# Hybrid decoder step on eight cores: embedding units moved to the front, k and v interleaved by input piece

## The chip, the cores and the metric

One Trainium2 chip, all 8 of its cores, one launch. The metric is the device time of one execution in microseconds, taken from the slowest core. Each core has a matrix engine (TensorE, PE in the rows), a vector engine (DVE), a scalar engine (ACT), GpSimd (POOL) and SyncE (SP), which here only starts transfers and waits. Lower is better.

## What is computed

One layer of a decoder. The batch is one prompt of 1024 positions and 8 samples of 4 positions, and the model width is 1024. All arithmetic is float32. Cut to what matters:

```python
h = rmsnorm(x, g_mix_norm)
z = h @ w_in                                     # 1024 -> 2304 columns
q, k, v, b_gate, c_gate, hc = split(z)           # 512 | 128 | 128 | 512 | 512 | 512
q, k = rope(rmsnorm(q)), rope(rmsnorm(k))
u = c_gate * hc
o_attn = windowed attention of q, k, v           # window 128, sinks; samples use a cache
o_conv = b_gate * conv3(past_conv ++ u)          # depthwise, width 3
x = x + concat(rmsnorm(o_attn), rmsnorm(o_conv)) @ w_o
x = x + square(relu(rmsnorm(x) @ w_up)) @ w_down         # 1024 -> 4096 -> 1024
x = x + sigmoid(rmsnorm(x) @ w_ple_gate) * (p @ w_ple)   # p: 256 columns
```

The last product, `p @ w_ple`, depends on nothing else in the layer: only on the input p and a weight of 1 MB. The new keys and values and the last two conv inputs are outputs too.

## The kernel before

Each core computes its own 128 prompt positions and one sample's 4 positions (132 columns), and recomputes k and v for the 128 positions ahead of its own, so k and v have 260 columns. Activations lie transposed: a tile is 128 features by positions. Every core reads all the weights itself.

All products are written as a list of **units** (`plan_units`, L59). A unit is one output tile of 128 features, made from 8 weight tiles of 128 x 128 (2 for the embedding units "p", 4 for the two halves "oc" and "oa" of the output projection, 32 for "dn"). Its name is a kind and a number. The order before is: k, v, q0 to q3, then c, h and b four times over, then p0 to p7, oc0 to oc7, oa0 to oa7, up0 to up31, dn0 to dn7, gt0 to gt7. A unit accumulates in one of three PSUM banks in turn, and the unit three places further on cannot begin before DVE has taken the result out.

The weights lie in memory as one stream of **chunks** of 512 KB in the order of use, two chunks (a pair, 1 MB) to a transfer. SBUF holds a ring of 12 pairs. SP issues the transfers in order on one queue (L288 to L305): first the chunk of k in two halves with the four pieces of x between them, then the chunk of v, then the pairs; behind pair 1 comes `const_in`, behind pair 2 `attn_in`, `smp_in` and the conv state (512 runs of 8 bytes, straight into `u`), behind pair 3 the input p. From pair 12 on a transfer waits until the chunks that it overwrites are used. The chunk of c0 and of h0 are pair 3, so the start of c0 is gated by that pair; the weights of p are one pair in the middle of the stream.

Everything that is not a product of the stream is a **step** with a name. `PE_AT` says behind which unit TensorE does its part of a step, `SIDE_AT` ahead of which unit's result DVE, ACT and POOL do theirs; each engine runs its list strictly in order. The steps that matter here:

- norm0 (PE L335, ACT L483, DVE L659): the sum of squares of x over all features, its root and reciprocal; nothing can be taken out of PSUM before it. The squares are ACT's (L477), their sums DVE's (L639, L642), and the gains h = x * g DVE's (L635).
- sums_k (PE L344): sum of squares of k for its norm, reading what ACT squares at L486.
- sums_q (PE L348, L350), then rope_q on DVE (L650, L696), then scores (PE L327, L368).
- pt (PE L382, L387): transposes of the probabilities, copied out by ACT (L523).
- sum_c (DVE L756), normc (PE L411, ACT L539): the norm of the conv group. oc_sum needs the squares (ACT L549) of all four b units.
- TensorE multiplies ones by ones 9 times ahead of everything (L449).

Of the kernel before, what the change touches and what calls it, by code (L numbers as in the profile page):

```python
# [53 lines left out]
X_PIECES = [slice(k, k + 2) for k in range(0, KT, 2)]  # L54
# [4 lines left out]
def plan_units():  # L59

    def whole(kind, n, c):
        return kind, n, [(c, k, k) for k in range(KT)]
# [7 lines left out]
    per = KT // PT_  # L70
    units += [("p", n, [(c + n // per, (n % per) * PT_ + k, k) for k in range(PT_)]) for n in range(KT)]
    c += KT // per
    for kind in ("oc", "oa"):
        units += [(kind, n, [(c + n // 2, (n % 2) * CT + k, k) for k in range(CT)]) for n in range(KT)]
        c += KT // 2
    units += [whole("up", n, c + n) for n in range(FT)]
    c += FT
    units += [("dn", n, [(c + n * FT // KT + k // KT, k % KT, k) for k in range(FT)]) for n in range(KT)]
    c += FT
    gate = [whole("gt", n, c + n) for n in range(KT)]  # L80
    units += [("early", n, tiles[:-1]) for _, n, tiles in gate[:EARLY]]
    units += [(kind, n, tiles[-1:] if n < EARLY else tiles) for kind, n, tiles in gate]
    return units, c + KT
# [4 lines left out]
UNIT = {name: u for u, name in enumerate((kind, n) for kind, n, _ in UNITS if kind != "early")}  # L88
# [4 lines left out]
for kind, n, tiles in UNITS:  # L93
    for i, (c, _, _) in enumerate(tiles):
        if i == len(tiles) - 1 or tiles[i + 1][0] != c:
# [5 lines left out]
WARM_UP = 9  # L101
# [10 lines left out]
SIDE_AT = {"norm0": ("k", 0), "norm_k": ("q", 2), "vt": ("q", 3), "gain_q": ("c", 0), "rope_k": ("q", 3), "norm_q": ("b", 0),  # L112
# [13 lines left out]
def layer(nc, ins, outs):  # L126
    ctx = ExitStack()
    with ctx:
# [16 lines left out]
        vec = place("vec", [P, NV])  # L145
# [30 lines left out]
        attn_in = place("attn_in", [P, 2 * WIN + 2 * QT + WIN + P])  # L176
        smp_in = place("smp_in", [16, WIN + SMP + NKV])
        p = place("p", [P, PT_, NM])
# [36 lines left out]
        mask, nsink, ck, cv = columns(attn_in, 2 * WIN, 2 * QT, WIN, P)  # L215
# [7 lines left out]
        vec_landed, const_landed, attn_landed, p_landed = map(sem, "vec_landed const_landed attn_landed p_landed".split())  # L223
        w_landed = [sem(f"w_landed{s}") for s in range(RING)]
        first_landed = [sem("first_landed0"), sem("first_landed1")]
# [60 lines left out]
        def _(sp):  # L286

            for i, ks in enumerate(X_PIECES):  # L288
                if i % 2 == 0:
                    half = slice(i // 2 * CHUNK // 2, (i // 2 + 1) * CHUNK // 2)  # L290
                    sp.dma_start(weights[:, 0, 0, half], ins["w"][0, :, 0, half]).then_inc(first_landed[i // 2], 16)  # L291
                sp.dma_start(x[:, ks, :], ins["x_t"][:, ks, :]).then_inc(x_landed[i], 16)  # L292
            sp.dma_start(weights[:, 0, 1, :], ins["w"][0, :, 1, :]).then_inc(w_landed[0], 16)  # L293

            small = {1: [(const_in[:, :], "const", const_landed)],
                     2: [(attn_in[:, :], "attn", attn_landed), (smp_in[:, :], "smp", attn_landed),
                         (u[:, :, 2 + OWN:4 + OWN], "state", attn_landed)],
                     3: [(p[:, :, :], "p_t", p_landed)]}
            for pair in range(1, CHUNKS // 2):
# [11 lines left out]
            sp.wait_ge(u_made, 2 * CT)  # L311
# [9 lines left out]
        def _(pe):  # L321
# [9 lines left out]
            def step(name):  # L331
                if name == "norm0":
                    pe.wait_ge(set_up, 1)
                    pe.wait_ge(x_summed, 3)
# [17 lines left out]
                if name == "scores":  # L352
                    pe.wait_ge(attn_landed, 16 * 3)
# [65 lines left out]
            def operand(kind, k):  # L419
# [7 lines left out]
                return {"p": p, "oc": mix_c, "oa": mix_a, "up": x1g, "dn": sq, "early": x2g, "gt": x2g}[kind][:, k, :]  # L427
# [532 lines left out]
```

## Time and profile before

| what | us |
|---|---|
| median of three runs | 216.12 (213.85 to 217.85) |
| profiled execution, span of the slowest core (core 0) | 212.4 |
| spans of cores 1 to 7 | 210.4, 211.4, 210.0, 210.8, 210.6, 210.2, 211.5 |
| TensorE busy on core 0 | 202.3 (95%) |
| DVE, ACT, POOL busy | 83.6, 37.1, 24.7 |
| moved by DMA | 55.67 MB, mean 262 GB/s |

The span runs from the first to the last instruction of one core. The profiled execution's own time is given by its span alone; the three times listed are 1.5 to 5.5 us above that span, which is the launch around it and the scatter of the runs. The chain of waits gives each piece of the work that ended last in order of time. In the rows of a timeline, what stands in brackets is how long the engine had been idle before, and what released it. A float32 product of one tile shows as two records.

### The profile page before, as it was taken

What the parts mean: (1) busy time and instruction counts of PE and PEld (TensorE: products, weight loads), DVE (VectorE), ACT (ScalarE), POOL (GpSimd) and SP (SyncE); (2) the same over time, 40 slices, a digit from 0 to 9 for tenths busy, and PEclk for the clock granted to TensorE, in tenths of its full rate; (3) what the DMA queues carried; (4) which work ended last, traced back from release to release, by engine and by line L of the source; (5) the groups of instructions that cost most, each with busy time, mean ns of one, the idle gap of its engine ahead of it and who ended that gap; (6) DMA issues with size and microseconds to landing.
All of it is one profiled execution on the core that took longest, in us unless ns stands there. A gap on an engine that the chain in (4) does not pass through costs nothing.

```text
span 212.4 us, 4075 instructions; the slowest of 8 cores (210.0 to 212.4 us)
## 1 busy us (share of the span) xinstructions
PE 202.3 (95%) x1703; PEld 197.1 (93%) x1703; DVE 83.6 (39%) x255; ACT 37.1 (17%) x90; POOL 24.7 (12%) x64
## 2 busy tenths in 40 slices
PE   7199999999999999999999999999999999999993
PEld 7179999899979999999999999999999999999993
DVE  0294487798774773233333333411110110011563
ACT  2224010369662140000000000000000000000421
POOL 0000012222202584000000000000101110111000
PEclk9759999999999999999999999999999999999999
DMA  5998999999999999999999999999988940000011
GB/s 73 300 375 273 322 323 341 343 346 339 341 346 332 338 344 336 346 341 321 339 335 322 352 339 332 329 289 343 267 333 270 267 181 3 0 0 3 13 51 40
DMA packets 10866, 55.67 MB, mean 262 GB/s; under 512 B 1840, under 2 KB 3264, under 8 KB 4576
## 3 DMA queue, kind: packets, MB, share of 16 engines
q1 hardware_dynamic: 10704, 55.39, 78.9%
q8 instruction: 13, 0.21, 0.4%
q10 hardware_dynamic: 144, 0.02, 0.1%
q14 instruction: 5, 0.04, 0.1%
HBM read 54.46 MB, written 1.08 MB: 261 GB/s over the span
## 4 chain that ended last, share of the span: by engine, by line
PE 84%; DMA 8%; SPq 4%; DVE 1%; issue 1%; ACT 0%
PE banks L462 80%; DMA weights<-in_w 8%; SPq L292 2%; SPq L305 1%; PE banks L368 1%; PE banks L396 1%; PE banks L382 1%; SPq L303 1%; DVE oc_sum L756 0%; SPq L291 0%; PE banks L348 0%; PE banks L327 0%; SPq L293 0%; DVE emb L798 0%; PE banks L402 0%
## 5 line engine op out<-in xcount | busy, mean ns | idle before, releaser
L462 PE MATMUL banks<-x1g,weights 128*128 128x132 f32 x512 | 57.9, 276 | 0.0
L462 PE MATMUL banks<-sq,weights 128*128 128x132 f32 x512 | 57.8, 276 | 0.0
L462 PEld LDWEIGHTS banks<-x1g,weights 128*128 128x128 f32 x512 | 57.8, 190 | 0.0
L462 PEld LDWEIGHTS banks<-sq,weights 128*128 128x128 f32 x512 | 57.7, 190 | 0.0
L462 PE MATMUL banks<-h,weights 128*128 128x134 f32 (+2 forms) x288 | 40.1, 300 | 4.8 <-DVE h L635 4.7
L462 PEld LDWEIGHTS banks<-h,weights 128*128 128x128 f32 x288 | 37.4, 196 | 7.0 <-issue 5.1
L823 DVE TENSOR_SCALAR relu<-banks 128x132 f32<-128x132 f32 x32 | 9.4, 295 | 37.9 <-PE banks L462 37.9
L558 ACT ACTIVATE x2g<-x,vec 128x132 f32<-128x132 f32 x8 | 3.2, 405 | 112.2 <-DVE x L829 112.2
L827 DVE TENSOR_TENSOR t_scaled<-banks,rvar 128x132 f32<-128x132 f32 x8 | 2.4, 295 | 51.4 <-PE banks L462 51.4
L462 PE MATMUL banks<-x2g,weights 128*128 128x132 f32 x128 | 14.7, 276 | 0.0
L462 PEld LDWEIGHTS banks<-x2g,weights 128*128 128x128 f32 x128 | 14.6, 190 | 0.0
L619 POOL TENSOR_TENSOR norm_new<-x 128x132 f32<-128x132 f32 x14 | 5.9, 420 | 45.3 <-DVE x L829 44.2
L825 DVE TENSOR_TENSOR sq<-relu 128x132 f32<-128x132 f32 x32 | 9.4, 295 | 1.1
L616 POOL TENSOR_TENSOR norm_sum<-x 128x132 f32<-128x132 f32 x2 | 0.8, 406 | 63.6 <-DVE x L829 62.6
L462 PE MATMUL banks<-mix_c,weights 128*128 128x132 f32 x64 | 7.8, 278 | 0.0
L462 PEld LDWEIGHTS banks<-mix_c,weights 128*128 128x128 f32 x64 | 7.4, 190 | 0.0
L462 PE MATMUL banks<-mix_a,weights 128*128 128x132 f32 x64 | 7.4, 276 | 0.0
L462 PEld LDWEIGHTS banks<-mix_a,weights 128*128 128x128 f32 x64 | 7.3, 190 | 0.0
L621 POOL TENSOR_TENSOR norm_sum<-norm_sum,norm_new 128x132 f32<-128x132 f32 x14 | 6.7, 476 | 1.1
L635 DVE TENSOR_SCALAR h<-x,vec 128x260 f32<-128x260 f32 x8 | 2.4, 345 | 9.2 <-DMA x<-in_x_t 9.2
L510 ACT ACTIVATE s_m<-s_m,stat 128x256 f32<-128x256 f32 x8 | 4.7, 593 | 1.8 <-DVE stat L726 1.8
L608 POOL TENSOR_TENSOR x<-t_scaled,x 128x132 f32<-128x132 f32 x8 | 3.7, 465 | 11.3 <-DVE t_scaled L815 11.3
(146 smaller groups left out, 142.2 us busy)
## 6 DMA issues: line engine op xcount, KB each, us to landing
weights<-in_w SPq DMA_DIRECT2D x49, 1024.0 KB, 16.3
x<-in_x_t SPq DMA_DIRECT2D x4, 260.0 KB, 8.0
out_y_t<-x SPq DMA_DIRECT2D x8, 66.0 KB, 1.6
weights<-in_w SPq DMA_DIRECT2D x2, 256.0 KB, 7.8
weights<-in_w SPq DMA_DIRECT2D x1, 512.0 KB, 7.6
const_in<-in_const SPq DMA_DIRECT2D x1, 388.0 KB, 10.3
out_u_t<-u SPq DMA_DIRECT2D x1, 272.0 KB, 5.7
attn_in<-in_attn SPq DMA_DIRECT2D x1, 260.0 KB, 10.7
```

The lines of the kernel that those rows point to most:

```text
L292: sp.dma_start(x[:, ks, :], ins["x_t"][:, ks, :]).then_inc(x_landed[i], 16)
L303: sp.dma_start(weights[:, pair % RING, :, :], ins["w"][pair]).then_inc(w_landed[pair % RING], 16)
L462: e = pe.matmul(bank, chunk(c)[:, t * P:(t + 1) * P], operand(kind, k), start=(i == 0 and not goes_on), stop=(last and kind != "early"))
L510: act.activation(s_m[:, j, i % 2, :], s_m[:, j, i % 2, :], ACT.Exp, bias=stat[:, nm, i:i + 1], scale=stat[:, rq, i:i + 1], accum_out=stat[ ...
L558: act.activation(x2g[:, n, :], x2[:, n, :], ACT.Copy, scale=vec[:, V_PLE + n:V_PLE + n + 1])\
L608: pool.tensor_tensor(x1[:, n, :], t_scaled[:, n % 2, :], x[:, n, MAIN], ALU.add).then_inc(xr_made, 1)
L619: pool.tensor_tensor(norm_new[:, n % 2, :], src[:, n, :], src[:, n, :], ALU.mult).then_inc(squared, 1)
L621: pool.tensor_tensor(norm_sum[:, :], norm_sum[:, :], norm_new[:, n % 2, :], ALU.add).then_inc(sums, 1)
L635: dve.tensor_scalar(h[:, k, :], x[:, k, :], vec[:, V_MIX + k:V_MIX + k + 1], None, ALU.mult).then_inc(h_made, 1)
L823: dve.tensor_scalar(relu[:, n % 2, :], out, 0.0, None, ALU.max).then_inc(free, 1)
L825: dve.tensor_tensor(sq[:, n, :], relu[:, n % 2, :], relu[:, n % 2, :], ALU.mult).then_inc(sq_made, 1)
L827: dve.tensor_tensor(t_scaled[:, n % 2, :], out, rvar1[:, :], ALU.mult).then_inc(free, 1)
```

## The change

The eight p units come first of all, with their weights in a place of their own (`w_p`, outside the ring) and the input p in one transfer with the vector constants (`vec_p`, on ACT's queue). Odd p results are taken out by ACT, even ones by DVE; both turn to the pieces of x only when the p units are behind them. The k and v units are cut into four parts each, one for each piece of x, and alternate: two k tiles, two v tiles, and again. x, `w_kv` and the first two quarters of `w_p` lie in memory piece by piece; chunks 2 to 5 come as four transfers of 512 KB, each half of a pair as it lies in memory, before the first whole pair. The conv state is eight more columns of `attn_in` and is copied into `u` by POOL. sums_k moves from behind q1 to behind q0, vt from q2 to q1, sums_q from h0 to c0, scores from c1 to b0, normc from p7 to b3; the steps of the other engines move with them. The squares' sum is made by adds instead of reductions. ACT does one root of a constant at its start, and TensorE does 13 products of ones instead of 9.

```diff
-    units = [whole("k", 0, 0), whole("v", 0, 1)]
-    units += [whole("q", m, 2 + m) for m in range(QT)]
-    c = 2 + QT
+    units = [("p", n, None, [(None, n * PT_ + k, k) for k in range(PT_)]) for n in range(KT)]
+    for i in range(PIECES):
+        for j, kind in enumerate("kv"):
+            tiles = [(i // 2, (i % 2) * 2 * PIECE + j * PIECE + t, PIECE * i + t) for t in range(PIECE)]
+            units.append((kind, 0, None if i == PIECES - 1 else i, tiles))
+    c = 2
+    units += [whole("q", m, c + m) for m in range(QT)]
+    c += QT
...
-    units += [("p", n, [(c + n // per, (n % per) * PT_ + k, k) for k in range(PT_)]) for n in range(KT)]
...
-WARM_UP = 9
+WARM_UP = 13
+
+ALONE = 6
...
-PE_AT = {"norm0": ("k", 0), "sums_k": ("q", 1), "vt": ("q", 2), "sums_q": ("h", 0), "scores": ("c", 1),
-         "pt": ("b", 3), "pv": ("oc", 0), "norma": ("oc", 5), "normc": ("p", 7),
-         "norm1": ("up", 2), "norm2": ("early", 1)}
-
-SIDE_AT = {"norm0": ("k", 0), "norm_k": ("q", 2), "vt": ("q", 3), "gain_q": ("c", 0), "rope_k": ("q", 3), "norm_q": ("b", 0),
-           "rope_q": ("h", 0), "mask_s": ("c", 3), "mask0": ("h", 1), "mask1": ("b", 1), "mask2": ("c", 2), "probs0": ("c", 2),
-           "mask3": ("h", 2), "probs1": ("h", 2), "probs2": ("b", 2), "probs3": ("h", 3), "probs_s": ("b", 3),
-           "pt": ("p", 0), "pv": ("oc", 1), "mix_a": ("oc", 3), "sum_c": ("p", 4), "norma": ("oa", 0), "normc": ("oc", 0),
+PE_AT = {"norm0": ("k", 0), "sums_k": ("q", 0), "vt": ("q", 1), "sums_q": ("c", 0), "scores": ("b", 0),
+         "pt": ("b", 3), "normc": ("b", 3), "pv": ("oc", 0), "norma": ("oc", 5),
+         "norm1": ("up", 2), "norm2": ("gt", 1, 0)}
+
+SIDE_AT = {"norm0": ("k", 0), "norm_k": ("q", 1), "vt": ("q", 2), "gain_q": ("c", 0), "rope_k": ("q", 3), "norm_q": ("b", 0),
+           "rope_q": ("h", 0), "mask_s": ("c", 3), "mask0": ("c", 1), "mask1": ("h", 1), "mask2": ("b", 1), "probs0": ("b", 1),
+           "mask3": ("c", 2), "probs1": ("c", 2), "probs2": ("h", 2), "probs3": ("b", 2), "probs_s": ("h", 3),
+           "pt": ("oc", 0), "sum_c": ("oc", 0), "normc": ("oc", 0), "pv": ("oc", 1), "mix_a": ("oc", 3), "norma": ("oa", 0),
...
-            for i, ks in enumerate(X_PIECES):
-                if i % 2 == 0:
-                    half = slice(i // 2 * CHUNK // 2, (i // 2 + 1) * CHUNK // 2)
-                    sp.dma_start(weights[:, 0, 0, half], ins["w"][0, :, 0, half]).then_inc(first_landed[i // 2], 16)
-                sp.dma_start(x[:, ks, :], ins["x_t"][:, ks, :]).then_inc(x_landed[i], 16)
-            sp.dma_start(weights[:, 0, 1, :], ins["w"][0, :, 1, :]).then_inc(w_landed[0], 16)
...
+            sp.dma_start(w_p[:, 0:512], ins["w_p"][0]).then_inc(wp_landed[0], 16)
+            sp.dma_start(w_p[:, 512:1024], ins["w_p"][1]).then_inc(wp_landed[1], 16)
+            sp.dma_start(w_p[:, 1024:2048], ins["w_p_rest"]).then_inc(wp_landed[2], 16)
...
+            x_piece(0)
+            kv_piece(0)
+            x_piece(1)
+            kv_piece(1)
+            x_piece(2)
+            x_piece(3)
+            kv_piece(2)
+            kv_piece(3)
+            for c in range(2, ALONE):
+                sp.dma_start(chunk(c), ins["w"][c // 2 - 1, :, c % 2, :]).then_inc(alone_landed[c - 2], 16)
+                if c == 2:
+                    sp.dma_start(const_in[:, :], ins["const"]).then_inc(const_landed, 16)
+            for pair in range(ALONE // 2, CHUNKS // 2):
...
+                if pair == ALONE // 2:
+                    sp.dma_start(attn_in[:, :], ins["attn"]).then_inc(attn_landed, 16)
+                    sp.dma_start(smp_in[:, :], ins["smp"]).then_inc(attn_landed, 16)
...
-            act.dma_start(vec[:, :], ins["vec"]).then_inc(vec_landed, 16)
...
+            act.dma_start(vec_p[:, :], ins["vec_p"]).then_inc(vec_landed, 16)
+
+            act.wait_ge(set_up, 3)
+            act.activation(root[:, 0:1], eps[:, 0:1], ACT.Sqrt)
...
+                if kind == "p" and n % 2:
+                    out, free, _ = unit_bank(kind, n)
+                    act.wait_ge(seg_done, UNIT_DONE[kind, n])
+                    act.activation(emb[:, n, :], out, ACT.Copy).then_inc(free, 1)
+                    if n == KT - 1:
+                        squares()
...
+                        pool.wait_ge(attn_landed, 16 * 2)
+                        pool.tensor_copy(u[:, :, 2 + OWN:4 + OWN], state.rearrange("p (j t) -> p j t", j=CT)).then_inc(u_made, 1)
...
+            def gains():
+                for i, ks in enumerate(X_PIECES):
+                    dve.wait_ge(x_landed[i], 16)
+                    for k in range(ks.start, ks.stop):
+                        dve.tensor_scalar(h[:, k, :], x[:, k, :], vec[:, V_MIX + k:V_MIX + k + 1], None, ALU.mult)\
+                            .then_inc(h_made, 1)
+                    if i:
+                        dve.wait_ge(x_squared, i + 1)
+                        if i > 1:
+                            dve.wait_ge(x_summed, i - 1)
+                        before = x_sq[:, 0:PIECE, :] if i == 1 else x_sum[:, :, :]
+                        dve.tensor_tensor(x_sum[:, :, :], before, x_sq[:, ks, :], ALU.add).then_inc(x_summed, 1)
+                dve.wait_ge(x_summed, PIECES - 1)
+                dve.tensor_tensor(x_sum[:, 0, :], x_sum[:, 0, :], x_sum[:, 1, :], ALU.add).then_inc(x_summed, 1)
...
+                if kind == "p" and n % 2:
+                    if n == KT - 1:
+                        dve.wait_ge(vec_landed, 16)
+                        gains()
+                    return
```

## Rows read from the trace of the kernel before

**Rows 1.** Chain of waits, core 0: start us, length us, what.
```profile
10.52 17.62 DMA weights<-in_w
28.27 3.89 PE banks L462 x32
33.08 3.82 PE banks L462 x32
36.91 0.70 issue
40.29 14.73 PE banks L462 x128
55.02 1.75 PE banks L382 x16
57.05 2.01 PE banks L462 x16
60.63 0.72 PE banks L462 x4
61.34 0.23 PE banks L411 x2
```

**Rows 2.** Chain of waits, core 3: start us, length us, what.
```profile
14.64 7.11 PE banks L462 x48
21.74 0.44 PE banks L344 x2
22.18 1.80 PE banks L462 x16
24.31 5.46 PE banks L462 x48
```

**Rows 3.** Stretches of core 0: length, busy by engine, clock, DMA share, GB/s.
```profile
0.00:10.00 10.00, 4.34 (x19) 4.18 (x20) 0.80 (x3) 2.10 (x3) 0.48 (x7) 0.91 0.75 173
10.00:15.00 5.00, 5.00 (x13) 3.88 (x13) 4.95 (x8) 1.73 (x3) 0.00 (x0) 0.51 1.03 385
15.00:20.00 5.00, 5.00 (x24) 4.10 (x23) 2.25 (x3) 1.76 (x2) 0.00 (x0) 1.00 0.86 268
20.00:25.00 5.00, 5.00 (x44) 4.94 (x43) 2.06 (x8) 0.90 (x2) 0.00 (x0) 1.00 0.93 327
```

**Rows 4.** Stretch of core 3.
```profile
0.00:15.00 15.00, 10.48 (x39) 8.44 (x40) 6.64 (x11) 4.12 (x6) 0.48 (x7) 0.89 0.84 218
```

**Rows 5.** Timeline of core 0, start: start us, us, engine, line, operation.
```profile
9.69 6.34 PE L462 MATMUL banks<-h,weights 128*128 128x260 f32 x16 [4.67 <-DVE h L635]
11.10 1.30 ACT L477 ACTIVATE x_sq<-x 128x520 f32<-128x520 f32 x2 [0.64 <-DMA x<-in_x_t]
16.73 1.28 ACT L483 ACT_TABLE_LOAD   x1 [4.32 <-PE banks L335]
18.53 1.78 DVE L659 RECIPROCAL rstd<-root 128x260 f32<-128x260 f32 x1 [2.71 <-ACT root L483]
20.81 0.42 ACT L486 ACTIVATE z_sq<-z 128x260 f32<-128x260 f32 x1 [2.31 <-DVE z L786]
```

**Rows 6.** Timeline of core 0, end of the conv group.
```profile
55.67 0.28 DVE L802 TENSOR_TENSOR b_z<-banks,rstd 128x132 f32<-128x132 f32 x1
57.66 0.31 ACT L549 ACTIVATE oc_sq<-oc 128x132 f32<-128x132 f32 x1 [1.94 <-POOL oc L604]
57.88 0.39 ACT L550 ACTIVATE mix_c<-oc,vec 128x132 f32<-128x132 f32 x1
58.17 2.04 ACT L523 ACTIVATE p_t<-banks 128x512 f32<-128x512 f32 x4
59.29 1.08 DVE L756 TENSOR_REDUCE oc_sum<-oc_sq 128x132 f32<-128x528 f32 x1
```

**Rows 7.** The same 3 us on core 0 and then on core 1, columns as in rows 3.
```profile
9.00:12.00 3.00, 2.31 (x6) 1.86 (x7) 2.75 (x5) 2.15 (x4) 0.00 (x0) 0.50 1.07 425
9.00:12.00 3.00, 3.00 (x8) 2.27 (x8) 2.69 (x6) 1.23 (x2) 0.00 (x0) 1.00 0.96 218
```

More of the change, by code:

```diff
@@ L53 @@
 CHUNK = KT * P
-X_PIECES = [slice(k, k + 2) for k in range(0, KT, 2)]
+PIECE = 2
+PIECES = KT // PIECE
+X_PIECES = [slice(k, k + PIECE) for k in range(0, KT, PIECE)]
 EARLY = 2
@@ L142, in layer @@
         weights = place("weights", [P, RING, 2, CHUNK])
-        vec = place("vec", [P, NV])
+        vec_p = place("vec_p", [P, NV + PT_ * NM])
+        w_p = place("w_p", [P, KT * PT_ * P])
         ones = place("ones", [P, P])
@@ L214, in layer @@
         ident, heads, cos, sin = columns(const_in, P, P, T, T)
-        mask, nsink, ck, cv = columns(attn_in, 2 * WIN, 2 * QT, WIN, P)
+        mask, nsink, ck, cv, state = columns(attn_in, 2 * WIN, 2 * QT, WIN, P, 2 * CT)
+        vec, p = columns(vec_p, NV, PT_ * NM)
         smask, nsink_s = columns(smp_in, WIN + SMP, NKV)
@@ L299, in _, with kv_piece @@
-            for pair in range(1, CHUNKS // 2):
+            sp.dma_start(w_p[:, 0:512], ins["w_p"][0]).then_inc(wp_landed[0], 16)
+            sp.dma_start(w_p[:, 512:1024], ins["w_p"][1]).then_inc(wp_landed[1], 16)
+            sp.dma_start(w_p[:, 1024:2048], ins["w_p_rest"]).then_inc(wp_landed[2], 16)
+            def kv_piece(i):
+                cols = slice((i % 2) * 512, (i % 2 + 1) * 512)
+                sp.dma_start(weights[:, 0, i // 2, cols], ins["w_kv"][i]).then_inc(kv_landed[i], 16)
@@ L442, in wait_operand @@
                     pe.wait_ge(sq_made, k + 1)
-                if kind in ("early", "gt"):
+                if kind == "gt":
                     pe.wait_ge(x2g_made, k + 1)
@@ L449, in _ @@
                 pe.matmul(banks[:, B7, 0:P], ones[:, :], ones[:, :], start=True, stop=True)
-            for kind, n, tiles in UNITS:
-                u_ = UNIT["gt" if kind == "early" else kind, n]
+            begun = set()
+            for kind, n, part, tiles in UNITS:
+                u_ = UNIT[kind, n]
                 bank = banks[:, u_ % BANKS, 0:width(kind)]
-                goes_on = kind == "gt" and n < EARLY
-                if u_ >= BANKS and not goes_on:
+                first = (kind, n) not in begun
+                begun.add((kind, n))
+                if u_ >= BANKS and first:
                     pe.wait_ge(bank_free[u_ % BANKS], u_ // BANKS)
@@ L460, in _ @@
                         wait_operand(kind, k)
+                    w = w_p if c is None else chunk(c)
                     last = i == len(tiles) - 1
-                    e = pe.matmul(bank, chunk(c)[:, t * P:(t + 1) * P], operand(kind, k), start=(i == 0 and not goes_on),
-                                  stop=(last and kind != "early"))
+                    e = pe.matmul(bank, w[:, t * P:(t + 1) * P], operand(kind, k), start=(i == 0 and first),
+                                  stop=(last and part is None))
                     if last or tiles[i + 1][0] != c:
                         e.then_inc(seg_done, 1)
-                for name in at.get((kind, n), []):
+                for name in at.get((kind, n) if part is None else (kind, n, part), []):
                     step(name)
@@ L896, in lay_out @@
     w_o = inputs["w_o"][0]
-    few = [tiles(inputs["w_ple"][0]), tiles(w_o[NQ * HD:]), tiles(w_o[heads])]
+    w_p = tiles(inputs["w_ple"][0]).transpose(1, 0, 2, 3).reshape(P, 4, -1)
+    few = [tiles(w_o[NQ * HD:]), tiles(w_o[heads])]
     stream = [np.stack(order).reshape(-1, P, CHUNK)]
```

114 lines of the change are left out of this document (54 added, 60 removed).

## The prediction, as it was written before the result

> **What bounds the kernel now.** The chain of waits comes first. From 28.27 us on it is TensorE almost without a hole on core 0 [rows 1], and ahead of that it is a transfer: the pair with c0's weights, issued at 10.52, in at 28.14, after which c0 starts. So on this core the queue of transfers sets the start of c0, and TensorE everything behind it. Core 3 had no such wait: its chain runs on TensorE through q2 to h0, with c0 at 24.31 + 1.80 = 26.1 [rows 2]. The reader should see two clocks in the first 28 us: bytes arriving, and TensorE working off what is there; the later one at c0 decides. The stretches give the byte clock [rows 3, 4], the timeline of the start the other one [rows 5]: TensorE begins its first k tile at 9.69, after 4.67 us of idling, and its granted clock is 0.51 in the stretch 10 to 15. Then comes the last place with a hole, at the end of the conv group: p units, a sum and normc [rows 1, 6].
>
> A tile of 132 columns takes 1.80 / 8 = 0.225 us and a q unit 1.80 [rows 2]. The 48 records at 14.64 are 8 v tiles and 16 q tiles, so a tile of 260 columns is (7.11 - 3.60) / 8 = 0.44 us and k with v 7.0 us. TensorE's total work does not change but for four products of ones, which lie in its idle start. What the change can give is only holes filled.
>
> **Part 1: bytes before c0.** Before, 0.52 MB (k), 1.07 (x), 0.52 (v), two pairs 2.10, constants 0.40, attention 0.27, vec 0.02 and pair 3 of 1.05 make 5.95 MB. After, 1.05 (w_p), 0.16 (vec_p), 1.07, 1.05 (k and v), four chunks 2.10, 0.40 and pair 3 of 1.05 make 6.88 MB: 0.93 MB more, since attn_in now stands behind pair 3. At 327 GB/s [rows 3] that is 2.8 us. The state's 512 tiny runs are gone; the rate in their stretch is 268 against 327 [rows 3], a loss of 5 x 59 / 327 = 0.9 us at most and nothing at least; I take 0.3. Net +2.5 us. By bytes alone 5.95 MB are through at 22.9 on core 0 (1.73 at 10 us, 3.66 at 15, 5.00 at 20), but the pair was complete at 28.14: one of its sixteen shares ran 5.2 us late. On core 3 the same pair was there by 26.1, so at most about 3 us late. After, on core 0's byte clock, 25.4, and so 28.4 with core 3's lag and 30.6 with core 0's.
>
> **Part 2: TensorE before c0.** The third x piece was complete at 11.10 + 0.64 = 11.7 with 1.6 MB through at about 9.6, a lag of 2 us for small transfers. After, the last k/v piece is byte 3.32 million: 14.1 on core 0, and 15.2 on core 3 (3.27 MB by 15.00 [rows 4]); complete at 16.1 to 17.2, the piece before it at 15.5 to 16.5. The p units (16 x 0.225 = 3.6 us) run as w_p lands, from 7 or 8 to 11 or 12, in time that was idle. The first two k/v pieces are done when the third arrives, so the end of v is 16.0 + 2 x 1.75 + 0.44 (norm0's product, as L344) = about 19.9. Before it was 14.64 + 8 x 0.44 = 18.1 on core 3. DVE and ACT turn to x only after p7, at 11 or 12, ahead of the second piece's landing, and the adds replace reductions of 1.9; covered by the wait for bytes. If bytes came 3 us sooner that order would show.
>
> Then sums_k. norm0's product now ends 0.9 us ahead of v's end. Behind it come ACT 0.5, DVE 1.78 [rows 5], k taken out 0.45, squared 0.42, and hand-overs of 0.15: ready 2.4 us after v's end, while q0 is done after 1.8. TensorE waits 0.6, and everything queued behind on it with it; before, q1 covered that (q1 ended first, at 21.74 on core 3). The table load of 1.28 leaves this chain, otherwise the wait would be 1.9. So c0 can start at 19.9 + 7.2 (q) + 0.6 + 0.44 + 0.33 (vt) = 28.5.
>
> The start of c0 is thus the later of 28.5 and 28.4 to 30.6. Before it was 28.27 on core 0 and 26.1 on core 3. The slowest core counts, so I take a lag between: 29.4, **+1.1 us** on core 0. Core 3 loses 2.4 here.
>
> SP issues six more transfers ahead of pair 3, but pair 3 was issued 12 us before its bytes ran; free. ACT's root and its wait for three memsets, and POOL's copy of the state ahead of u0, lie in idle time of both; zero, and at worst 0.3 us on POOL, which DVE's first conv step would see.
>
> **Part 3: c0 to b3.** Same units, sums, scores. Between sums_q and scores stood two units (3.82), then a hole of 0.70 [rows 1], which waits for rope_q on DVE. After, h0 and b0 stand there, two units again: the same hole. The softmax steps move one unit earlier with scores. Zero, 26.75 us as before, give or take 0.5.
>
> **Part 4: the conv group's end.** Before, from b3's end (55.02) to oc0 (61.57): pt 2.03, p 2.01, a hole of 1.57, the rest of p 0.72, normc 0.23: 6.55 us. After, pt 2.03, then normc must wait for oc_sum and for two of ACT's four p_t copies. Counted from b3's end, before: b_z at 0.65, mix_c done at 3.25, the copies from 3.15, oc_sq done at 2.95, the reduction of 1.08 [rows 6]. DVE took b3 0.65 late because of probs_s, which now goes before it; so all this comes 0.6 earlier. Sum ready at 2.35 + 1.1 = 3.45, two copies at 2.6 + 1.0 = 3.6; normc from 3.65 to 3.9. So a hole of 1.6 us stands where the p units stood. Saved 6.55 - 3.9 = **2.65 us** (2.05 if DVE is still late). Then pv needs all four copies, at 4.6, and TensorE gets there at 4.8: free. Behind it nothing changes.
>
> **Sum.** +1.1 - 2.65 = -1.5 us against the profiled execution: 212.4 becomes 210.9. The listed runs have a median of 216.12, 3.7 above that span; on it, 214.6 us. What the change moves out of the middle (4.3 us with its hole) is paid back as later x, a wait at sums_k and a hole at normc.
>
> **Rivals.** (A) **The early bytes come sooner.** In the first 10 us core 0 moved 173 GB/s [rows 3] and later 327; if contiguous pieces lift that start, or the late share goes with the tiny runs, c0 is bound by TensorE alone: p done at 11.5, then 7.0 + 0.44 gives 19.0 at the earliest, less 0.9 if p starts at 7; c0 at 26.7, -1.6 on core 0, and -2.65: -4.2 us, 211.9. For it: the start is the slowest stretch. Against: the rate there is low for all kinds of transfer, and core 3 gains only 2 even so. The chip's pairs of cores also share something: core 0 moved 425 GB/s while core 1 moved 218 [rows 7]. The Trainium skill, HBM Reference, section Access, has it that the two cores of a domain share its bandwidth, about 358 GB/s each; by it the added 0.93 MB costs 2.6 us instead of 2.8, and no layout lifts both cores beyond. The trace agrees in that 425 and 218 average 322. Chance 0.15.
>
> (B) **Half-pair transfers are slow, ends slower.** Core 1's 218 GB/s [rows 7] fell where the chunk of v, half of a pair, was moving. Now four such chunks come in a row: 2.1 MB at 218 instead of 327 is +3.2 us at c0. It decides once the transfers are the later clock, beyond 28.5. With core 0's lag: 30.6 + 3.2 = 33.8, +5.5 - 2.65 = +2.9, 219.0 us. The Trainium skill, DMA: Bandwidth & Descriptors, section Bandwidth, would speak for it: batch transfers to 1 MiB or more for at least 75% of peak. Against it: core 0 ran 425 GB/s in the same stretch with pieces of 256 and 512 KB. Chance 0.15, and a third of that beyond 2%.
>
> (C) **No gain at all**, the parts cancel: core 0's lag stays (+2.3) and DVE still takes b3 late (-2.05), +0.3, 216.4. Chance 0.2. My forecast keeps 0.5.
>
> **Numbers.** 2% of 216.12 is 4.3 us, about what this kernel's scatter (213.85 to 217.85) lets a measurement tell. Only A's far end passes it downward: 0.13 faster. B's far end upward: 0.05. Within: 0.82. The range runs from 211.0 (A, its lower runs) to 217.6 (C, and half way to B).
>
> **What would show it.** First tile of p at 7 to 8.5 us; v ends near 19.9; a gap of about 0.6 ahead of sums_k; c0 at 28.5 to 30 on most cores, with the wait named a transfer; the hole of 0.7 ahead of scores unchanged; 3.9 us between b3's end and oc0 with a hole of about 1.6 at L411's successor; no granted clock of 0.5 after the first p tiles. I am wrong if c0 starts before 27.5 or after 31, or if the end of the conv group is not shorter by 2 us or more.

## The result, and the profile after

The changed kernel took 217.68 us (median of four runs, 217.27 to 218.17). The kernel before took 215.21 in four runs beside it (213.85 to 217.85). The ratio is 1.0109, with a 95% interval of 1.0064 to 1.0155: slower, by about 2.3 us, and inside the 2% that I had called no change. I had forecast 214.6, a gain of 1.5. (Runs in a slower state, in which a die ran at a lower clock or the time stood clearly above the same kernel's other runs, are left out of the ratios below, and the cores of such a die out of what is read from a trace.) The measured time lies just above the range of 211.0 to 217.6, and it has the other sign.

In the profiled execution the spans of cores 0 to 7 were 214.4, 213.6, 214.9, 211.5, 215.1, 212.3, 212.5 and 215.6. The slowest core is now core 7; it was core 0, with 212.4. The chain of waits of core 7 after the change (start us, length us, what) answers to [rows 1]:

```profile
10.79 20.83 DMA weights<-in_w
31.76 2.06 PE banks L500 x16
38.57 0.71 issue
61.48 0.98 ACT p_t L564 x2
62.59 0.46 PE banks L444 x2
63.05 1.16 PE banks L500 x8
64.22 3.25 PE banks L429 x8
```

The same chain on core 3, which answers to [rows 2]:

```profile
10.23 18.96 DMA weights<-in_w
29.33 2.07 PE banks L500 x16
61.52 1.87 PE banks L429 x8
```

Two things are to be seen. First, c0 (the piece of 16 products that follows the transfer) starts at 31.76 on core 7 and 29.33 on core 3, and on both what it waited for is the pair with its weights. Before, core 0's c0 waited for its transfer too, until 28.27, and core 3's did not. Second, pv (line 429), eight products, takes 3.25 us on core 7 and 1.87 on core 3. The same instructions run at different clocks.

TensorE's timeline of core 7 (start us, us, engine, line, operation; in brackets the idle time before and what ended it) shows the steps of the start and of the end of the conv group:

```profile
6.14 1.98 PE L500 MATMUL banks<-vec_p,w_p 128*128 128x132 f32 x16
17.85 0.60 PE L368 MATMUL banks<-x_sum,ones 128*128 128x260 f32 x2
21.84 0.68 PE L377 MATMUL banks<-z_sq,const_in 128*128 128x260 f32 x2 [0.59 <-ACT z_sq L527]
27.97 2.04 PE L500 MATMUL banks<-h,weights 128*128 128x132 f32 x16 [1.32 <-DMA weights<-in_w]
31.76 2.06 PE L500 MATMUL banks<-h,weights 128*128 128x134 f32 x16 [1.75 <-DMA weights<-in_w]
62.59 0.46 PE L444 MATMUL banks<-oc_sum,ones 128*128 128x132 f32 x2 [2.05 <-ACT p_t L564]
```

Without the two waits for weights, 1.32 ahead of q3 and 1.75 ahead of c0, TensorE would have started c0 at 28.7 at the latest (q3, started after a wait, itself took 0.25 longer).

The stretches of core 7 and then of core 3 (length, busy by engine, granted clock, DMA share, GB/s), with columns as in [rows 3]:

```profile
14.00:18.00 4.00, 4.00 (x19) 3.16 (x18) 2.64 (x7) 1.02 (x2) 0.00 (x0) 1.00 0.97 204
...
22.00:26.00 4.00, 4.00 (x33) 3.63 (x33) 2.90 (x6) 0.48 (x1) 0.48 (x1) 1.00 1.01 294
...
64.00:68.00 4.00, 4.00 (x17) 1.62 (x16) 1.27 (x2) 1.58 (x3) 0.46 (x1) 0.63 1.01 328
...
14.00:18.00 4.00, 3.79 (x18) 2.98 (x17) 2.73 (x7) 1.07 (x2) 0.00 (x0) 1.00 0.95 185
64.00:68.00 4.00, 4.00 (x37) 3.97 (x37) 2.17 (x8) 0.86 (x3) 1.39 (x3) 1.00 0.98 346
```

The DMA engines are busy throughout (share 0.97 and 0.95) and yet deliver 204 and 185 GB/s in 14 to 18, where I had reckoned with 327. All eight cores dip there, to 185 to 221; in the kernel before they moved 307 to 342 in the same 4 us. Further down, core 7's granted clock over 64 to 68 is 0.63, a mix of the two levels (1.2 and 2.4 GHz), while core 3 stays at 1.00. The engine had idled 2.05 us just before, on both.

The sum for core 7 stands against its own trace of before, where the span was 211.5. Its chain of waits there had these pieces:

```profile
25.77 5.46 PE banks L462 x48
54.09 1.75 PE banks L382 x16
```

The 48 records are q3, c0 and h0, so c0 began at 25.77 + 1.82 = 27.6. After, c0 is +4.2, and its unit, started after a wait, takes 2.06 instead of 1.82, +0.25. The conv group's end, from b3's end to the end of normc, is 4.54 instead of 6.55, -2.0. From oc0 to oa0 it is 11.85 instead of 10.20, +1.65. That makes +4.1, and the span grew by 4.1. On core 3, where c0 had begun at 26.1, +3.2, +0.25 and -2.0 make +1.45, and the span grew by 1.5. From oa0 to the end both kernels take 140.8 us. The forecast for the slowest core was 210.9 and 215.6 was measured, 4.7 more: 2.4 of it is c0 at 31.76 instead of 29.4, 0.6 the conv group's end, and 1.65 the stretch from oc0 to oa0.

### The profile page after: what moved, and what is told of

Same layout as the page of the kernel before. It is cut to its first block, busy times and chain, and to the rows that moved or that the text cites. A ratio compares the mean times of both kernels' runs of the same rounds, so it can differ in the third digit from the quotient of the medians.

```text
span 215.6 us, 4100 instructions; the slowest of 8 cores (211.5 to 215.6 us)
## 1 busy us (share of the span) xinstructions
PE 203.8 (95%) x1711; PEld 197.0 (91%) x1711; DVE 81.5 (38%) x252; ACT 37.0 (17%) x94; POOL 24.7 (11%) x65
## 4 chain that ended last, share of the span: by engine, by line
PE 75%; DMA 10%; DVE 6%; SPq 4%; ACT 2%; issue 2%; POOL 1%; POOLq 0%
PE banks L500 71%; DMA weights<-in_w 10%; PE banks L429 2%; SPq L328 1%; SPq L317 1%; SPq L314 1%; DVE stat L770 1%; PE banks L401 1%; DVE s_m L767 1%; ACT s_m L551 1%; DVE conv L860 1%; ACT s_s L544 0%; ACT p_t L564 0%; PE banks L381 0%; DVE conv L863 0%
## 5 line engine op out<-in xcount | busy, mean ns | idle before, releaser
L500 PE MATMUL banks<-h,weights 128*128 128x134 f32 (+2 forms) x288 | 38.5, 291 | 3.4 <-DMA weights<-in_w 3.1
L500 PEld LDWEIGHTS banks<-h,weights 128*128 128x128 f32 x288 | 35.4, 190 | 6.1 <-issue 4.5
L605 ACT ACTIVATE x2g<-x,vec_p 128x132 f32<-128x132 f32 x8 | 3.2, 404 | 112.0 <-DVE x L882 112.0
L500 PEld LDWEIGHTS banks<-x2g,weights 128*128 128x128 f32 x128 | 14.6, 190 | 0.0
L484 PE MATMUL banks<-ones 128*128 128x128 f32 x26 | 5.3, 395 | 1.0 <-POOL eps L623 1.0
L484 PEld LDWEIGHTS banks<-ones 128*128 128x128 f32 x26 | 5.1, 306 | 1.0 <-POOL eps L623 1.0
## 6 DMA issues: line engine op xcount, KB each, us to landing
weights<-in_w SPq DMA_DIRECT2D x46, 1024.0 KB, 16.3
```

Source lines behind the costliest of these rows:

```text
L484: pe.matmul(banks[:, B7, 0:P], ones[:, :], ones[:, :], start=True, stop=True)
L500: e = pe.matmul(bank, w[:, t * P:(t + 1) * P], operand(kind, k), start=(i == 0 and first), stop=(last and part is None))
L605: act.activation(x2g[:, n, :], x2[:, n, :], ACT.Copy, scale=vec[:, V_PLE + n:V_PLE + n + 1])\
```

## The experiments

Three causes were to be told apart. Theory H: the four half-pair transfers (chunks 2 to 5) are slow, because each takes 4 KB out of every row of 8 KB, and c0 waits for them. Against it stood the plain byte clock: 0.93 MB more ahead of c0 make it late whatever the layout. It is rival M in the recorded texts. The third was theory C (G there): the hole of 2 us ahead of normc, once p units no longer fill it, costs a fall of the clock besides its own length. All ratios are to the kernel before, run beside.

**e1_pairs.** Chunks 2 to 5 come as two whole pairs of 1 MB, the constants behind the first of them and attention's behind pair 3. Order and bytes are otherwise those of the changed kernel.

```diff
-ALONE = 6
+ALONE = 2
```

> The changed kernel with chunks 2 to 5 brought in as two pairs of 1 MB again, the constants behind the first of them. Theory H (half pairs are slow): in the changed kernel the rate fell to 165 to 200 GB/s while chunk 2 was moving (14 to 18 us) and to 230 to 290 around chunk 5; with pairs the rate stays near 330, pair 3 lands 1.5 to 2.5 us earlier, c0 starts at 28.5 to 29.5 on the slow cores, span 1.5 to 2.5 us shorter than the changed kernel. Rival M (more bytes ahead of pair 3 and a slow switch to larger pieces whatever their layout): pair 3 lands within 0.5 us of where it did, the time stays, or q0 and q1 start later and it grows by up to 1 us.

Measured: 1.0012 (0.9973 to 1.0051). No core waits for weights at c0 any more; sums_q's first product comes at 29.7 to 31.2 us (31.2 to 33.7 in the changed kernel). The dip is gone: over 14 to 18 the eight cores move 289 to 333 GB/s, close to the 330 that theory H had expected. On core 7 and core 3:

```profile
14.00:18.00 4.00, 4.00 (x20) 3.48 (x19) 1.88 (x5) 0.26 (x1) 0.00 (x0) 1.00 0.99 289
14.00:18.00 4.00, 4.00 (x19) 3.22 (x18) 2.49 (x6) 0.87 (x2) 0.00 (x0) 1.00 0.96 313
```

**e2_contig.** The same four transfers of 512 KB at the same places in the queue, but each from a contiguous block.

```diff
-sp.dma_start(chunk(c), ins["w"][c // 2 - 1, :, c % 2, :]).then_inc(alone_landed[c - 2], 16)
+sp.dma_start(chunk(c), ins["w_alone"][c - 2]).then_inc(alone_landed[c - 2], 16)
```

> The changed kernel with chunks 2 to 5 each contiguous in memory instead of 4 KB out of each 8 KB row. If the row pitch of 8 KB is what makes the 4 KB pieces slow (theory H in its layout form), the dip at 14 to 18 us goes away and c0 starts 1.5 to 2.5 us earlier. If it is the size of the pieces or the switch from 2 KB to 4 KB pieces, nothing changes (within 0.5 us). The w_p rest, contiguous 4 KB pieces, already ran at 340 ns a piece for about 1 us, which speaks for the second.

Measured: 0.9961 (0.9915 to 1.0007). The same stretch of cores 7 and 3, and then two pieces of core 7's chain of waits:

```profile
14.00:18.00 4.00, 3.61 (x17) 2.82 (x16) 2.39 (x5) 0.64 (x1) 0.00 (x0) 1.00 1.03 297
14.00:18.00 4.00, 3.24 (x16) 2.48 (x15) 2.70 (x7) 1.08 (x2) 0.00 (x0) 1.00 1.04 301
```

```profile
24.92 5.43 PE banks L500 x48
30.35 1.04 PE banks L381 x8
```

The rate is 297 and 301 instead of 204 and 185 (293 to 330 on all eight cores instead of 185 to 221) with the same transfers, sizes and order: only the place in HBM differs. The changed kernel's transfers were run twice more, in e3 and e4, and there the stretch was at 177 to 246 again, with a wait at c0 on every core. The 48 records are q2, q3 and c0 without a wait, so c0 starts at 24.92 + 2 x 1.81 = 28.5. The plain byte clock is refuted, since no byte was taken away. e1 shows that two whole megabytes serve as well: its ratio and e2's overlap. The Trainium skill, DMA: Bandwidth & Descriptors, section Bandwidth, has the rule to batch transfers to 1 MiB or more; here it made no difference, since half megabytes in a full queue ran at 297 and 301 GB/s and megabytes at 289 and 313. The same page, section Latency and other measured facts, gives rates that fall with the pitch of the rows, from 207 GB/s at 512 KiB to 103 at 4 MiB, for copies between tensors in HBM. The trace agrees that the pitch can matter for the same bytes, here at 8 KB and for loads into SBUF, which e12 limits.

The rate is about half of the delay. The first 28 us of core 7 in the changed kernel and then in e2:

```profile
0.00:28.00 28.00, 24.14 (x146) 21.24 (x146) 13.01 (x32) 6.42 (x13) 1.22 (x8) 1.00 0.88 251
0.00:28.00 28.00, 25.41 (x158) 23.24 (x159) 13.15 (x31) 6.43 (x13) 1.22 (x8) 1.00 0.92 266
```

That is 7.0 MB against 7.4. The 6.88 MB counted ahead of c0 were thus through at about 27.5 in the one and 26 in the other (estimates from these rows and the rates of 22 to 26), 1.5 us apart. But the pair with c0's weights landed at 10.79 + 20.83 = 31.62, 4.1 behind its bytes, while in e2 TensorE found it there at 28.5, so at most 2.5 behind them. With the half pairs the last share of a transfer came later as well.

**e3_filler.** The changed kernel with eight products of ones in the hole ahead of normc, written into the bank that oc0 fills next.

```diff
+pe.wait_ge(bank_free[first_bank], UNIT["oc", 0] // BANKS)
+for _ in range(8):
+    pe.matmul(banks[:, first_bank, 0:P], ones[:, :], ones[:, :], start=True, stop=True)
```

> The changed kernel with 8 more products of ones by ones (128 columns, 0.22 us each, 1.8 us together) inside the hole of about 2 us ahead of normc, so that TensorE does not stand still there; they write a PSUM bank that the next unit overwrites. Theory G (the granted clock falls to half because of this hole, on cores 0, 2, 4 and 7, and costs 1.6 us behind it): no core shows a half clock at 60 to 68 us, the cores come within 1 us of where core 3 stood in relation to its c0, the slowest span is 1.3 to 1.8 us shorter. Rival (the fall of the clock comes from elsewhere, or costs nothing on the slowest core): time as the changed kernel.

Measured, on core 0 (a core that had lost clock after the change):

```profile
59.72 2.05 PE L445 MATMUL banks<-ones 128*128 128x128 f32 x16
61.85 0.46 PE L448 MATMUL banks<-oc_sum,ones 128*128 128x132 f32 x2
63.14 1.94 PE L429 MATMUL banks<-p_t,v_t 128*64 128x512 f32 x8
```

The fill fits into the hole and costs nothing: b3's end to oc0 stays at 4.54 us. pv takes 1.94 on this core, and oc0 to oa0 takes 10.20 on all eight; in the changed kernel four cores had needed 11.50 to 11.85. The times allow no ratio (the lowest was 215.86), so this verdict rests on the trace. In the same run the clock fell in another place, on cores 1 and 4, whose waits for weights at c0 were the longest of the run, 2.75 and 3.03. Core 1:

```profile
32.16 3.21 PE L504 MATMUL banks<-h,weights 128*128 128x134 f32 x16 [2.75 <-DMA weights<-in_w]
```

That unit should take 2.06, and from sums_q to b3's end this core took 27.70 instead of 24.69. Core 4 lost 1.5 in the same unit. A late transfer can thus cost more than its wait. It need not: core 1 of the changed kernel waited 2.42 at c0 and kept 1.00.

**e4_cover.** The changed kernel with TensorE's order at the conv group's end changed to pt, oc0, normc, oc1, pv.

```diff
-"pt": ("b", 3), "normc": ("b", 3), "pv": ("oc", 0), "norma": ("oc", 5),
+"pt": ("b", 3), "normc": ("oc", 0), "pv": ("oc", 1), "norma": ("oc", 6),
```

> The changed kernel with the order pt, oc0, normc, oc1, pv on TensorE instead of pt, normc, oc0, pv, oc1 (and the attention group's norm one unit later). The hole ahead of normc of 2.05 us is then filled by oc0 (0.9 us) and pv waits for less. If the hole and the fall of the clock behind it are both as read: 1 us from the hole on every core, and 1.6 us from the clock on those where it fell: slowest span 2 to 2.7 us shorter than the changed kernel, at or a little under the kernel before. If the hole only moves (oc0 waits for mix_c, pv for the copies): 0 to 0.5 us from the hole, and the clock's 1.6 only if two short holes don't bring it down.

Measured: 1.0034 (0.9963 to 1.0105). Core 3:

```profile
58.80 1.56 PE L500 MATMUL banks<-mix_c,weights 128*128 128x132 f32 x8
60.93 0.46 PE L444 MATMUL banks<-oc_sum,ones 128*128 128x132 f32 x2 [0.57 <-ACT p_t L564]
```

One unit stands in the hole and 0.57 of it is left. b3's end to oa0 takes 14.03 on all eight cores, against 14.74 in the changed kernel, and 16.3 to 16.4 there on the cores whose clock fell. No core loses clock in this place. The waits ahead of c0 are as they were.

Taken over all traces, the clock fell here on 13 of the 30 cores that had the hole of 2.05 us (4 of 8 in the changed kernel, 5 of 8 in e1, 4 of 8 in e2, none of 6 in e8) and on none of the 32 in e3, e4, e5 and e11, where the hole is filled or cut to 0.57.

**e5_contig_cover** and **e11_contig_cover_again**, one kernel, made of e2 and e4 together.

> Chunks 2 to 5 contiguous and the order pt, oc0, normc, oc1, pv, together. Each took a part of its own: contiguous chunks ended every wait for weights ahead of c0 (sums_q at 29.8 to 31.5 us instead of 31.2 to 33.7), the order cut b3 to oa0 from 14.7 (16.4 where the clock fell) to 14.0. If they add: sums_q near 30.3, b3 to oa0 14.0 on every core, spans 209.5 to 211, 0.9 to 1.4% under the kernel before. If they do not add (a wait moves to DVE): spans 211 to 213.

> A second timing of the embedding units in front with contiguous chunks and the covered hole, now beside the two with the embedding units late. Spans 209.5 to 210.5 as before; 0.5 to 1.2% under the kernel before. If the place of the embedding units is worth nothing, e9 and this one are within 0.5 us; by the stretches read so far e9 should be 1 us shorter.

Measured: spans of 209.2 to 210.4 in the first (times of 212.63 and 212.88, too few for a ratio); 0.9881 (0.9802 to 0.9960) in the second, spans 209.6 to 211.8. The two repairs add up, each ratio against the kernel before beside it: from 1.0109 the layout alone takes 0.015 (e2), the order alone 0.0075 (e4), and both 0.023. With both, the change is worth about 1%, near what I had forecast for it (214.6 / 216.12 = 0.993).

**e6_moved_back.** e5 with sums_k behind q1, vt behind q2 and scores behind c1, where they stood before, and the other engines' steps for them moved along.

```diff
-"sums_k": ("q", 0), "vt": ("q", 1), "sums_q": ("c", 0), "scores": ("b", 0),
+"sums_k": ("q", 1), "vt": ("q", 2), "sums_q": ("c", 0), "scores": ("c", 1),
```

> As the one before, and sums_k again behind q1 and scores again behind c1 (with the masks' and probabilities' steps as in the kernel before), while sums_q stays behind c0. The holes of 0.6 us ahead of sums_k and of 0.7 to 1.2 ahead of scores should go: norm0 to sums_q 11.6 instead of 12.2, and no hole ahead of scores; 1.3 to 1.8 us less than the one before, spans 208 to 209.5. Rival: DVE is then one unit later at the end and b3 to oa0 grows by 0.5 to 1 us, which leaves 0.5 us of gain; or DVE is the bound in the middle and sums_q to b3 keeps its length.

Measured: no ratio, and spans of 209.4 to 211.5 on the four cores that can be read (2 to 5). Core 3 had 209.4:

```profile
20.82 2.07 PE L500 MATMUL banks<-h,weights 128*128 128x132 f32 x16 [0.17 <-DVE z L839]
30.17 1.05 PE L381 MATMUL banks<-const_in,z_sq 128*128 128x2 f32 x8 [0.97 <-ACT z_sq L534]
```

The step of sums_k is a miss. Its hole shrinks to 0.17, but one of 0.97 stands ahead of sums_q, because DVE's and ACT's steps for k now delay those for q; norm0 to sums_q takes 12.8 instead of 12.2. The step of scores is a hit: sums_q to b3's end falls from 25.2 to 24.03 on this core. The conv group's end gives 0.3 of it back (oc0 to oa0 12.18 instead of 11.91). On the other three the clock fell right behind the new hole ahead of sums_q (0.89 to 1.10 us there, 0.97 on core 3, which kept 1.00), and sums_q to b3's end took 25.70. Core 4:

```profile
30.50 1.05 PE L381 MATMUL banks<-const_in,z_sq 128*128 128x2 f32 x8 [1.10 <-ACT z_sq L534]
```

So the length of a hole does not by itself tell whether the clock falls behind it.

**e7_contig_p_late.** e2 with the p units back between b3 and oc0, and their weights behind pair 8, where nobody waits for them.

> The changed kernel with chunks 2 to 5 contiguous, but the embedding units back between b3 and oc0, their 1 MB of weights behind pair 8, normc behind p7, and DVE and ACT at x from the start. It tells what moving the embedding units to the front is worth once the transfers are in order. By my working the front place costs 2 us at the start of norm0 (17.9 against 15 to 15.5) and gives 4.3 of work in the middle less 2.3 of hole: about equal, this kernel within 0.7 us of the contiguous one without a fallen clock, 211 to 212.5. If instead the bytes of w_p were hidden (rival), this kernel is 2 us slower than the contiguous one.

Measured, core 0:

```profile
14.52 0.60 PE L370 MATMUL banks<-x_sum,ones 128*128 128x260 f32 x2
57.22 2.08 PE L502 MATMUL banks<-vec_p,w_p 128*128 128x132 f32 x16 [1.09 <-ACT emb L593]
```

norm0 comes at 13.7 to 14.6 us on seven cores, 14.3 in the middle, where the changed kernel has 17.9: 3.6 earlier. b3's end to oc0 takes 7.43 instead of 4.54, with 1.1 of it a new hole, in which p's results wait for ACT, since ACT copies p_t first. So p in front costs 3.6 and gives 2.9: the spans, 209.7 to 210.5 (and 213.3 on core 3, which had a late transfer), lie even below e2's 210.6 to 213.9 (210.6 to 211.4 on e2's cores that kept their clock), and no core loses clock here.

**e8_no_w_p.** The changed kernel without w_p's transfers; the p products multiply by ones, so the embedding product of p is left out.

> The changed kernel without the three transfers of w_p; the embedding units multiply by ones instead, so the embedding's product is left out of what is computed. 1.05 MB less ahead of everything. If the start is paid in bytes: norm0 at 14.5 to 15.5 instead of 17.9 (3 us), and c0 about 3 us earlier, since pair 3 lands 3 us earlier too. If TensorE or DVE sets norm0 (embedding units first, gains behind them): norm0 no earlier than 16.5.

Measured: norm0 at 16.3 to 17.2, only 1.3 earlier with 1.05 MB less. DVE's timeline of core 0 and TensorE's:

```profile
9.44 0.29 DVE L848 COPY emb<-banks 128x132 f32<-128x132 f32 x1 [0.61 <-PE banks L497]
9.65 1.14 DVE L681 TENSOR_SCALAR h<-x,vec_p 128x260 f32<-128x260 f32 x4
10.14 6.38 PE L497 MATMUL banks<-h,weights 128*128 128x260 f32 x28 [0.29 <-DVE h L681]
16.36 0.60 PE L364 MATMUL banks<-x_sum,ones 128*128 128x260 f32 x2
```

The gains of x start only behind p6's copy, and k and v behind the gains: what they need lands ahead of them, and TensorE is without a wait from 10.14 on. So of the 3.6 us that p in front costs, w_p's bytes are 1.3 and the place of the eight units the rest. There is no wait for weights at c0, as expected of fewer bytes, and the spans are 209.3 to 210.3. The dip comes along with the half pairs, to where they now run: 162 to 220 GB/s over 12 to 14 us.

**e9_late_cover.** e7 with e4's order at the conv group's end; DVE takes all p results, and the sum oc_sum stands ahead of p6's.

```diff
-"normc": ("p", 7), "pv": ("oc", 0), "norma": ("oc", 5),
+"normc": ("oc", 0), "pv": ("oc", 1), "norma": ("oc", 6),
...
-"sum_c": ("p", 4),
+"sum_c": ("p", 6),
```

> Chunks 2 to 5 contiguous, k and v interleaved, but the embedding units back between b3 and oc0 (all taken out by DVE, the sum of the conv group's squares ahead of the seventh), and TensorE's order oc0, normc, oc1, pv. With the embedding units late alone, norm0 came at 13.7 to 14.6 us and b3 to oc0 took 7.43 with a hole of 1.1 and ACT's order in the way. Expected: b3 to oa0 15.9 to 16.3 us instead of 17.6, norm0 near 14.2, spans 208 to 209 us, 1.0 to 1.5% under the kernel before. If DVE cannot keep up with eight copies and the sum: b3 to oa0 17, spans 209 to 210.

Measured: 0.9840 (0.9792 to 0.9888), median 211.76. Spans 208.3 to 209.8; b3's end to oc0 5.84, oc0 to oa0 10.60. Beside e11, with p in front and both repairs, the median span is 1.2 us shorter (208.7 against 209.9), though the intervals of the two ratios overlap.

**e10_late_cover_scores.** e9 with scores behind c1, and the mask and probability steps where they were before.

> As the one before, with scores behind c1 instead of b0 and the mask and probability steps as in the kernel before. In an earlier run this took sums_q to b3 from 25.2 to 24.0 on a core with an even clock. Expected: the same 1.2 us off, spans 207 to 208. Rival: pt then waits for the probabilities or b3 is taken later, and 0.3 to 1 us comes back behind b3.

Measured: 0.9777 (0.9716 to 0.9838), median 210.4, spans 207.2 to 208.4. On core 4 no bracket is left at the conv group's end:

```profile
56.96 1.06 PE L502 MATMUL banks<-mix_c,weights 128*128 128x132 f32 x8
57.86 0.39 PE L446 MATMUL banks<-oc_sum,ones 128*128 128x132 f32 x2
58.09 1.06 PE L502 MATMUL banks<-mix_c,weights 128*128 128x132 f32 x8
59.08 1.94 PE L431 MATMUL banks<-p_t,v_t 128*64 128x512 f32 x8
```

sums_q to b3's end is 24.03, and with the p units as cover nothing of it is given back. This version beats both kernels: it keeps the change's interleaved k and v, adds e2's contiguous chunks, and drops the change's first step, p in front.

**e12_before_halves.** The kernel before with its pairs 1 and 2 taken as four half-pair transfers.

```diff
-sp.dma_start(weights[:, pair % RING, :, :], ins["w"][pair]).then_inc(w_landed[pair % RING], 16)
+if pair in (1, 2):
+    for c in (2 * pair, 2 * pair + 1):
+        sp.dma_start(chunk(c), ins["w"][pair, :, c % 2, :]).then_inc(alone_landed[c - 2], 16)
```

> The kernel before, with one edit: pairs 1 and 2 (chunks 2 to 5) come as four transfers of half a pair, 4 KB out of each 8 KB row, as in the changed kernel. If such transfers are slow in themselves: a stretch at 150 to 220 GB/s of about 2 us appears between 12 and 20 us, pair 3 lands 1 to 2.5 us later, c0 waits for it on most cores (before only on core 0), span 0.5 to 2 us longer. If they are slow only behind the small contiguous pieces of the changed kernel: no change.

Measured: 1.0019 (0.9965 to 1.0073), no loss. Core 0 and then core 1:

```profile
14.00:18.00 4.00, 4.00 (x19) 3.48 (x20) 1.50 (x1) 1.76 (x2) 0.00 (x0) 1.00 0.96 266
14.00:18.00 4.00, 3.15 (x15) 2.45 (x14) 1.37 (x2) 1.67 (x2) 0.00 (x0) 1.00 1.03 399
```

One core of each neighbouring pair dips (0, 3, 5 and 6, to 230 to 266 GB/s) and the other runs above what it had (1, 2, 4 and 7, 354 to 399); ahead of c0 there is nothing but a wait of 0.37 on one core. So half pairs do not make a kernel slower by themselves. They do in the changed kernel's place, right behind the small contiguous pieces, where both cores of every pair dip at once. What differs there (all eight cores reading the halves at the same moment, or which part of HBM the pieces lie in) was not told apart, and stays open.

## Why the prediction was wrong

**The step that failed is Part 1**, the byte clock. I counted 0.93 MB more at one rate, 327 GB/s, and got c0 on the slowest core from 28.27 to 29.4, +1.1. It was 31.76, beyond the 31 that I had named as a sign of being wrong: +4.2 on core 7 against itself, +3.2 on core 3, +2.4 on core 0. The bytes were counted right; the rate was not, since over 14 to 18 us it was 204, 185 and 218 on cores 7, 3 and 0, and 294, 265 and 269 over 22 to 26. So the byte clock stood at about 27.5 on core 7 where I had 25.4. The lag of 4.0 that I had put on top was 4.1 there, but it was no constant of the core, as e2 shows, where it was 2.5 at most. That is rival B's mechanism, to which I gave 0.15; it was right in kind and in the condition, that it decides beyond 28.5. Its price of +3.2 came out: TensorE waited 3.07 us in all on core 7, and e2 took 3.2 us of the total away (1.0109 to 0.9961 of 215). The c0 that it gave, 33.8, did not, since it stood on core 0's old lag of 5.2. That its total of +2.9 is the nearest to the measured 2.3 is in part luck: its c0, 2 us too late, stands in for the longer hole and the clock, which it did not have. I had waved B off with core 0's 425 GB/s [rows 7], a stretch in which one core had it and its neighbour paid with 218. (The sharing of a domain's bandwidth, which the prediction takes from the Trainium skill, HBM Reference, stands there in the section Specifications (TRN2).)

**Part 2 held in its sum.** norm0 ran at 17.85 and v ended at 19.3 (forecast 19.9); the hole ahead of sums_k was 0.59 (0.6); TensorE was ready for c0 at 28.7 at the latest, and at 28.5 in e2 (28.5). The 0.6 us at v's end goes back, in part at least, to a row that I misread: the 0.64 in [rows 5] is the idle time ahead of 11.10, so the third x piece was there at 11.1 and not at 11.7, and my lag for small transfers was too long by as much. The first p tile came at 6.14, earlier than 7 to 8.5. What I missed in it: the p units cost the start more than their bytes. I let them run in idle time and DVE and ACT turn to x "ahead of the second piece's landing". e7 and e8 show that they come first in the queue of every engine, and norm0 is 3.6 us later for it.

**Part 3 held in the changed kernel, and only because c0 was late.** Over c0 to b3's end core 7 took 58.51 - 31.76 = 26.75 (26.75), with the hole ahead of scores at 0.71 (0.7). In e1, e2 and e5, where c0 starts without a wait (27.3 to 29.7), the hole is 1.1 and sums_q to b3's end takes 25.2 instead of 24.69; that the late c0 had let DVE catch up is my reading, and no run shows it apart. So with the transfers in order this part costs 0.5 us, and e10, with scores behind c1, gets back that and the old hole. Rival A found nothing: no start was earlier.

**Part 4 had the right mechanism and the wrong size, and it lacked a term.** Saved were 2.0, not 2.65: the hole was 2.05, not 1.6. I had written that DVE took b3 late because of probs_s, that probs_s now goes before it, "so all this comes 0.6 earlier". Core 7's timeline, DVE and POOL:

```profile
57.27 0.15 DVE L780 TENSOR_TENSOR stat_s<-stat_s 16x2 f32<-16x2 f32 x1 [1.03 <-ACT stat_s L546]
57.99 0.28 DVE L849 TENSOR_TENSOR h_z<-banks,rstd 128x134 f32<-128x134 f32 x1
58.41 0.46 POOL L644 TENSOR_TENSOR u<-c_z,h_z 128x130 f32<-128x130 f32 x1 [3.02 <-DVE h_z L849]
58.55 0.30 DVE L855 TENSOR_TENSOR b_z<-banks,rstd 128x132 f32<-128x132 f32 x1 [0.28 <-PE banks L500]
59.07 0.29 DVE L858 TENSOR_SCALAR conv<-u,vec_p 128x134 f32<-128x134 f32 x1 [0.22 <-POOL u L646]
61.21 1.06 DVE L807 TENSOR_REDUCE oc_sum<-oc_sq 128x132 f32<-128x528 f32 x1 [0.36 <-ACT oc_sq L596]
```

b3's end is at 58.51. b_z begins 0.04 behind it, as forecast (0.65 before). But the steps of probs_s now stand ahead of h3's: DVE waits 1.03 for ACT there, takes h_z only at 57.99, POOL can make `u` only at 58.41, and the conv steps wait for `u`. So the wait went from b_z to its neighbour one unit earlier. ACT's copies of p_t began 2.9 to 3.0 behind b3's end, where I had put 2.6, and normc was done at 4.54 instead of 3.9. Normc itself took 0.46 behind its wait, where I had 0.25. I priced the step that moved and not what it moved in front of. The term that I lacked altogether is the clock: I had written that none of 0.5 would show after the first p tiles, and on cores 0, 2, 4 and 7 it fell behind this hole, for another 1.3 to 1.65 us. e3 and e4 take the idle time away, and the fall goes with it. The Trainium skill, TensorE: Matmul & The Clock Gate, Part 1, says that the gate follows how busy the engine has lately been; the trace agrees in that every fall between 20 and 200 us came at or right behind an idle time, 2.05 us here, 2.75 and 3.03 in e3 and about 1 in e6. But cores 1, 3, 5 and 6 had the same hole and kept 1.00, so the hole makes the fall possible and does not settle it; what does is open.

**The sum.** With e2's layout and a filled hole the change comes out at 0.988 (0.9802 to 0.9960, e11), with the 0.993 forecast inside the interval. Part by part it is not the forecast: c0 starts by 28.9 on seven cores, where I had 29.4; sums_q to b3's end is 0.5 longer; and b3's end to oa0 takes 14.03, where I had 3.9 + 10.2 = 14.1, but by an order of steps that I had not forecast. Rival C had the conv group's end right (-2.05), but only the old lag at c0 and no clock. The sign turned on two terms: about 3 us of slow transfers and about 1.6 us of clock.

## What to carry to other kernels

When a transfer is cut into pieces, lay out each piece contiguously as well (here worth 3.2 us in one place of the queue and nothing in another), and read the rate in its own stretch: a mean rate from another stretch of the trace hides the dip that decides. Work that is ready early is not free to run early: put ahead of the critical units it takes their place on every engine's queue, here 3.6 us against 2.9 given back. And ask what the moved work was covering; a hole of TensorE is priced by its length plus the clock that it may cost, and the cheapest filling is an independent unit from behind it.

## What the runs showed of the hardware

- Four half-pair transfers (4 KB of every 8 KB row) ran at 185 to 221 GB/s over 14 to 18 us on all eight cores with the DMA engines busy at 0.94 and more; contiguous ones in the same place at 293 to 330 (e2). The same half pairs in the kernel before cost nothing: one core of each neighbouring pair had 230 to 266 and the other 354 to 399 (e12).
- With the half pairs the pair behind them landed 4.1 us behind its bytes on core 7, without them at most 2.5 (e2).
- A hole of 2.05 us on TensorE, alike on all cores, was followed by a lower granted clock on four of eight cores (0.63 over 64 to 68 on core 7), waits of 2.75 and 3.03 us by another such fall (e3, cores 1 and 4), and holes of 0.89 to 1.10 us by one on cores 2, 4 and 5 (e6). A wait of 2.42 us on core 1 of the changed kernel was not.
- Taking 1.05 MB out of the start made the k and v units only 1.3 us earlier (e8), where 327 GB/s would have made it 3.2.
